# Two-stage hybrid encoder step on one core: input weights by groups in a shared home, loads moved ahead, queries split early, output products two tiles behind

## The chip, the cores and the metric

One core of one Trainium2 chip runs the whole program. The metric is the device time of one execution in microseconds; the kernel before took 1875.71 us (median of 3 runs, 1874.71 to 1877.98). The engines are TensorE (PE), VectorE (DVE), ScalarE (ACT), GpSimd (POOL) and SyncE (SP), which issues nearly all transfers.

## The reference

One layer of a hybrid encoder over 2048 new prompt rows and 32 rows of a running stream with 1024 cached rows. Cut to what matters:

```python
def _layer(x, ...):
    h = _rmsnorm(x, g_pre)
    proj = jnp.einsum('bld,de->ble', h, w_in)
    u_a, gate_a, q, k, v, qi, ki, wi, gate_b = jnp.split(proj, _SPLITS, axis=-1)
    y_a, new_pool = _pool_mixer(u_a, pool_hist, pos0, w_pool, pool_scale)
    ...
    y_b = _dsa_attention(q, qi, wi, k_all, v_all, ki_all, pos0, rel_bias)
    mixed = jnp.concatenate([y_a * jax.nn.silu(gate_a), y_b * jax.nn.silu(gate_b)], axis=-1)
    out = jnp.einsum('ble,ed->bld', mixed, w_out)
    return x + _rmsnorm(out, g_post), k, v, ki, new_pool
```

The pool mixer takes means over trailing windows of 2 to 16 rows and a small matrix per group. The attention scores all visible keys with a small indexer (8 heads of 32), keeps the 256 best per query, and does softmax attention over them (8 query heads, 2 key heads, 64 wide) with a bias by distance. Everything is float32.

## The kernel before, in words

The rows are 17 tiles of 128: 16 of the prompt, and tile 16 (`ST`) with the 32 stream rows. There are two program blocks, with a barrier between them that waits for all stores of the first.

**The first block** (`phase1`) follows one list of steps, made by `phase1_steps`; each engine walks the list and does its own part of each step, in that order. Steps: `N` norms a tile of x, `H` transposes it into `hT`, `TM` projects one tile to keys, values and indexer parts, `GB`, `Q`, `GA`, `U` project a block of up to four tiles (`BLOCKS`) to 128 columns each of the attention gate, the queries, the pool gate and the pool input, four groups of each; `TR` transposes keys and indexer queries; `PD` and `PL` are the pool branch; `I` are the indexer's scores, spread between the projections' matmuls; `SL`, `SP`, `SM` search the 256th best score of tiles 2 to 5; `NP` writes the last pool rows. Projections of kind `TM`, `H`, `Q` and `U` share banks 0 and 1 in turn (`fa_full`, `fa_free`), gates use bank 2, the pool and transposes bank 3, each reused when it is freed. The whole of `w_in` stands in `W` and is scaled by `g_pre` in two halves by VectorE, the second at the first `TM` step. Queries, gates, pool output and scores go to scratch in HBM. The exponentials of the bias table stand in `G` (8 partitions); ScalarE issues their write to `bias_scratch`, repeated for 128 partitions, at the first `TR` step, and SyncE waits for it (`bias_out`) at the block's end.

**The second block** (`phase2`) has steps t. In step t TensorE does the logits and weighted values of tile t (`A`: four matmuls into a bank and one on `E` two jobs later), the plain logits whose maxima tile t+1 needs (`M`), and the output product of tile t-1 (`O`: two halves of eight matmuls, four on `ma`, the gated pool output, four on `yT`, the gated attention output, all in one bank). ScalarE does the exponentials and, for tile t+3, the first 16 rounds of the search on `S`; VectorE rounds 16 to 25 for tile t+2, the maxima, the reciprocals of the sums and the post-norm; GpSimd multiplies by the bias `EB`, by the reciprocal and the gate, and adds the residual. The series are merged by position with `in_order`:

```python
        before = t - 1 if 0 <= t - 1 < NT else None
        ...
                        ([("M", *m) for m in maxima_of(t + 1)], 0.08, 0.78),
                        (outs[:4], 0.04, 0.3), (outs[4:8], 0.42, 0.62), (outs[8:], 0.68, 0.98))
```

The search of ScalarE runs in steps 3 to 13, that of VectorE in steps 4 to 14. Queries come back from HBM as `q`; ScalarE rounds them to `qh` (`high`), GpSimd makes `ql = q - qh` (`low`). SyncE issues in order: q(0), `EB` (3 MB), q(1), mask 2, `wout` (4 MB), `gpost`, three rows of `S`; then per step t the gate, the mask of tile t+3 (only for tiles 3 to 5, once tile t's logits are done), `S`, `ma`, q(t+2), the result and x. `vx` (values) comes over ScalarE's queue. The first output product waits for `wout` and `ma` and stands in TensorE's order at the beginning of step 1.

## Time and profile before

| what | value |
|---|---|
| median of 3 runs | 1875.71 us (1874.71 to 1877.98) |
| profiled execution, own time | 1873.14 us |
| its span | 1871.3 us |
| TensorE, VectorE, ScalarE, GpSimd busy | 87%, 67%, 48%, 23% |
| mean granted clock of TensorE | 0.945 |
| moved by DMA | 107.39 MB, 57 GB/s over the span |

The busy share is a mean over stages with different limits, so the stretches below say more than it. The span runs from the first to the last instruction; the execution's own time has some 2 us more around it. The first block ends and the second begins near 878 us.

### The profile page before, as it was taken

The numbers are of one execution on the slowest core, as the hardware profiler recorded it, in microseconds if no ns is written. First come the engines' busy times: TensorE is split into PE (matmuls) and PEld (weight loads), VectorE is DVE, ScalarE is ACT, GpSimd is POOL, SyncE is SP. The second block draws the span as 40 slices with busy tenths as digits, with TensorE's granted clock in tenths as the row PEclk, the third lists the DMA queues.
The fourth block names the chain that finished last, engine by engine and source line by source line (L and its number), as shares of the span: only waits on it lengthen the run. The fifth ranks groups of instructions, "written<-read, shape, count | busy, mean of one in ns | idle before, by whom it ended". The sixth has DMA issues, their size and how long they took to land.

```text
span 1871.3 us, 17741 instructions
## 1 busy us (share of the span) xinstructions
PE 1619.6 (87%) x5191; PEld 892.3 (48%) x5191; DVE 1246.7 (67%) x3000; ACT 905.4 (48%) x1681; POOL 437.2 (23%) x341
## 2 busy tenths in 40 slices
PE   2999899979888798886487899899999999999996
PEld 1545555545444577664243444444444444454542
DVE  3212656677676865764233899999999999885412
ACT  2112223233323334542127899888888887633331
POOL 0000100010000101001243454434433334332342
PEclk9999899999999899988598899999999999999998
DMA  8350201020111011003712221112210110101000
GB/s 318 63 73 30 70 34 40 34 77 33 37 49 44 35 42 36 30 35 92 232 38 94 74 68 61 41 46 65 67 40 29 58 40 6 42 4 46 29 29 17
DMA packets 85587, 107.39 MB, mean 57 GB/s; under 512 B 17158, under 2 KB 64838, under 8 KB 85363
## 3 DMA queue, kind: packets, MB, share of 16 engines
q1 hardware_dynamic: 80330, 101.54, 16.3%
q10 hardware_dynamic: 5160, 4.71, 2.1%
q8 instruction: 42, 0.69, 0.2%
q14 instruction: 55, 0.44, 0.1%
HBM read 67.15 MB, written 39.09 MB: 57 GB/s over the span
## 4 chain that ended last, share of the span: by engine, by line
PE 22%; DVE 19%; issue 5%; ACT 3%; POOL 2%; DMA 1%; SPq 1%; POOLq 0%; DVEq 0%; ACTq 0%
PE wide L1521 7%; PE wide L1506 6%; DVE above L306 6%; DVE max_junk L1584 3%; DVE den L1599 2%; PE bank L1486 2%; PE bank L1487 2%; PE bank L1488 2%; POOL E L1365 2%; PE bank L1491 2%; PE bank L1473 1%; DVE S L340 1%; ACT act_junk L1415 1%; DMA q<-q_scratch 1%; DVE reach L344 1%
## 5 line engine op out<-in xcount | busy, mean ns | idle before, releaser
L785 PE MATMUL bank<-hT,W 128*128 128x512 f32 (+2 forms) x1280 | 490.2, 526 | 1.5 <-ACT kq L699 1.0
L1365 POOL TENSOR_TENSOR E<-E,EB 128x512 f32<-128x512 f32 x174 | 255.9, 1474 | 465.5 <-ACT E L1448 465.2
L785 PEld LDWEIGHTS bank<-hT,W 128*128 128x128 f32 x1280 | 243.9, 197 | 173.8 <-issue 150.7
L1448 ACT ACTIVATE E<-bank 128x512 f32<-128x512 f32 x290 | 171.7, 592 | 259.0 <-PE bank L1491 258.1
L1506 PE MATMUL wide<-E,vx 128*128 128x512 f32 x544 | 285.2, 606 | 4.0 <-POOL E L1365 4.0
L1415 ACT ACTIVATE act_junk<-S,minus_cand 128x1152 bf16<-128x1152 f32 (+9 forms) x165 | 246.3, 1493 | 2.4
L765 ACT ACTIVATE relu<-wide 128x1024 f32<-128x1024 f32 (+7 forms) x192 | 153.3, 803 | 184.5 <-PE wide L800 129.2
L1045 DVE SCALAR_TENSOR_TENSOR S<-relu,wi,S 128x1024 f32<-128x1024 f32 (+7 forms) x168 | 170.0, 1012 | 81.8 <-ACT relu L765 74.3
L1584 DVE CUSTOM_DVE_ANT_0 max_junk<-bank,mask 128x512 bf16<-128x512 f32 (+3 forms) x230 | 136.7, 613 | 103.7 <-PE bank L1473 78.3
L306 DVE TENSOR_SCALAR_CACHE_REDUCE above<-S,search 128x1152 bf16<-128x1152 f32 (+9 forms) x110 | 188.2, 1711 | 0.8
L1473 PE MATMUL bank<-k,qh 128*128 128x512 f32 (+3 forms) x214 | 143.5, 688 | 40.6 <-DVE mxp L1584 25.6
L1521 PE MATMUL wide<-wout,ma 128*128 128x512 f32 x272 | 145.6, 629 | 24.3 <-ACT osb L1441 17.0
L1486 PE MATMUL bank<-qh,k 128*128 128x512 f32 x272 | 158.4, 582 | 4.7 <-issue 2.6
L1521 PE MATMUL wide<-wout,yT 128*128 128x512 f32 x272 | 142.6, 622 | 15.4 <-POOL yT L1327 15.4
L638 POOL TENSOR_TENSOR win<-U 128x512 f32<-128x512 f32 (+11 forms) x20 | 19.0, 951 | 580.5 <-ACT U L717 580.5
L800 PE MATMUL wide<-kiT,qiT 96*128 96x512 f32 (+3 forms) x304 | 138.0, 525 | 16.2 <-ACT relu L765 16.2
L785 PE MATMUL bank<-W,hT 128*128 128x296 f32 (+1 forms) x544 | 146.2, 409 | 2.5 <-ACT hT L686 2.5
L1506 PEld LDWEIGHTS wide<-E,vx 128*128 128x128 f32 x544 | 105.0, 194 | 47.0 <-POOL E L1365 7.9
L785 PEld LDWEIGHTS bank<-W,hT 128*128 128x128 f32 x544 | 105.7, 197 | 31.1 <-issue 7.6
L1488 PE MATMUL bank<-identb,mask 128*128 128x512 bf16 x290 | 115.4, 398 | 0.0
L1491 PE MATMUL bank<-shift,onesb 128*128 128x512 bf16 x290 | 112.5, 388 | 0.0
L1487 PE MATMUL bank<-ql,k 128*128 128x512 f32 x272 | 109.6, 403 | 0.0
(183 smaller groups left out, 2128.7 us busy)
## 6 DMA issues: line engine op xcount, KB each, us to landing
q<-q_scratch SPq DMA_DIRECT2D x68, 128.0 KB, 2.9
xs<-x_prompt SPq DMA_DIRECT2D x16, 512.0 KB, 4.2
xr<-x_prompt SPq DMA_DIRECT2D x16, 512.0 KB, 5.3
y_prompt<-osb SPq DMA_DIRECT2D x16, 512.0 KB, 3.6
W<-w_in SPq DMA_DIRECT2D x8, 768.0 KB, 17.5
s_scratch<-S SPq DMA_DIRECT2D x11, 512.0 KB, 2.6
gb<-gb_scratch SPq DMA_DIRECT2D x17, 256.0 KB, 5.5
ma<-ma_scratch SPq DMA_DIRECT2D x17, 256.0 KB, 4.8
```

Source lines behind the costliest of these rows:

```text
L306: dve.tensor_scalar((B.above, B.reach)[i][:, 0:s.shape[1]], s, B.cand[:, i:i + 1], None, ALU.is_ge, ALU.add, accum_out=B.cnt[:, i:i + 1]). ...
L765: act.activation(relu[:, k % 2, 0:b - a], wide[k % 2][:, 0:b - a], ACT.Relu)\
L785: mm = pe.matmul(out, stationary(c), moving(c), start=(c == 0), stop=(c == DC - 1))
L1045: dve.scalar_tensor_tensor(row, relu[:, k % 2, 0:b - a], w, row, ALU.mult, ALU.add)\
L1365: pool.tensor_tensor(E[:, k % 4], E[:, k % 4], EB[:, kv * GRP:(kv + 1) * GRP, off:off + P], ALU.mult)\
L1415: act.activation(act_junk[:, 0:w], S[:, sslot(u), 0:w], ACT.Sign, bias=minus_cand[:, u % 2:u % 2 + 1], accum_out=act_sum[:])\
L1448: act.activation(E[:, k % 4], banks[2 + k % 2][:].rearrange("p (j n) -> p j n", j=GRP), ACT.Exp).then_inc(fl_free, 1)
L1473: pe.matmul(max_banks[k % 3][:, 0:b - a], qh[:, t % 2, kv, j, :], keys[:, a:b], start=True, stop=True)\
L1486: pe.matmul(bank, keys, qh[:, t % 2, kv], start=True, stop=False)
L1506: pe.matmul(wide[0][:, kv * 512:(kv + 1) * 512], values[:, kt, kv:kv + 2, :].rearrange("p a d -> p (a d)"), E[:, k % 4].rearrange("p j n - ...
L1521: mm = pe.matmul(wide[1][:, 0:512], stat, wout[:, c, i * 512:(i + 1) * 512], start=(c == 0), stop=(c == DC - 1))
L1584: dve.tensor_tensor_reduce(junk[:, k % 2, 0:b - a], max_banks[k % 3][:, 0:b - a], mask[:, t % 3, a:b], 1.0, LEAST, ALU.add, ALU.max, mxp[: ...
```

## The change

The weights of the input projection lie in HBM by groups now, each group of 128 columns (512 KB) contiguous by partition, and the eight parts of the token projection apart. In SBUF all lie in one tile `home`, which both blocks share; parts of it are reused in the second block as `EB`, one row of `S`, `wout`, `vx` and `ma` (`homes`). What it does:

1. Token projection 0 comes right behind tile 0's transposes, x tiles 1 to 3 are loaded between the weights, and VectorE scales groups one by one (`WT`, `WG`) ahead of their use.
2. `G` is no tile of its own; the exponentials stand in `sga`, and the first `GA` step of ScalarE waits for `bias_out`.
3. The last block of tiles projects `U` and `GA` first, `GB` and `Q` last, and as groups of weights are done with, SyncE loads `EB`, `vx`, `S` of tile 6 and half of `wout` over them (`early_loads`). `NP` moves there too.
4. Queries are split in the first block: ScalarE writes the high part, VectorE the low part (and frees the bank), two stores. `high` and `low` of the second block go; SyncE loads `qh` (three buffers) and `ql` (two).
5. Output products, their reading and the post-norm stand one step later (`t - 2`, `t - 3`), in other positions, and there is one step more.

```diff
+BASE = {"GB": C_GB, "Q": C_Q, "GA": C_GA, "U": C_U}
+FIRST_ORDER = [(kind, g) for g in range(4) for kind in ("GB", "Q", "GA", "U")]
+LAST_ORDER = [(kind, g) for g in range(4) for kind in ("U", "GA")] + [(kind, g) for g in range(4) for kind in ("GB", "Q")]
+GROUP = DC * P
+TMW = C_GB - C_K
...
-    steps = [("N", 0), ("N", 1), ("N", 2)]
+    steps = [("N", 0), ("WT",), ("N", 1), ("N", 2)]
+    unscaled = list(FIRST_ORDER)
...
+                    if b == 0 and j == 0:
+                        project(("TM", 0), 0)
...
+            if t:
+                project(("TM", t), 1 + sum(taking))
+                pool_part()
...
+                scale(2)
...
+        home = sb(ctx, "home", [P, 16 * GROUP + DC * TMW], F32)
...
+    EB = home[:, 0:6 * GROUP].rearrange("p (h n) -> p h n", h=NH)
+    S0 = home[:, 6 * GROUP:8 * GROUP]
+    wout = home[:, 8 * GROUP:16 * GROUP].rearrange("p (c n) -> p c n", c=DC)
+    vx = home[:, 16 * GROUP:16 * GROUP + NPT * 3 * HD].rearrange("p (j a d) -> p j a d", j=NPT, a=3)
+    ma = home[:, 16 * GROUP + NPT * 3 * HD:16 * GROUP + NPT * 3 * HD + 2 * NG * P]\
+        .rearrange("p (i g n) -> p i g n", i=2, g=NG)
+    return EB, S0, wout, vx, ma
...
-        G = sb(st, "G", [NH, GLEN], F32)
+        G = sga[:].rearrange("p a n -> p (a n)")[0:NH, 0:GLEN]
...
+                load_x(0, order[0])
                 sp.dma_start(gpre[:], A["g_pre"]).then_inc(gpre_in, 16)
                 sp.dma_start(onehot, A["bucket_onehot"]).then_inc(bias_in, 16)
                 sp.dma_start(relb[:], A["rel_bias"]).then_inc(bias_in, 16)
-                w_rows = A["w_in"][0].rearrange("(c p) n -> c p n", p=P)
                 for c in range(DC):
-                    sp.dma_start(W[:, c, C_K:COLS], w_rows[c, :, C_K:COLS]).then_inc(wa_in[c], 16)
-                for c in range(DC):
-                    sp.dma_start(W[:, c, 0:C_K], w_rows[c, :, 0:C_K]).then_inc(wb_in[c], 16)
+                    if c == 2:
+                        load_x(1, order[1])
+                    sp.dma_start(WT[:, c, :], A["w_in"][:, 16 * GROUP + c * TMW:16 * GROUP + (c + 1) * TMW])\
+                      .then_inc(wt_in[c], 16)
+                load_x(2, order[2])
+                for k, part in enumerate(FIRST_ORDER):
+                    if k == 2:
+                        load_x(3, order[3])
+                    i = LAST_ORDER.index(part)
+                    sp.dma_start(home[:, i * GROUP:(i + 1) * GROUP], A["w_in"][:, i * GROUP:(i + 1) * GROUP])\
+                      .then_inc(wg_in[k], 16)
...
+                    if s == ("GB", last_block, 0):
+                        sp.wait_ge(fa_full, fa["U", last_block, 2] + 1)
+                        sp.wait_ge(fg_full, fg["GA", last_block, 2] + 1)
+                        sp.wait_ge(bias_out, 16)
+                        sp.dma_start(EB, bass.AP(g_dram.tensor, P - 1, [[GLEN - 1, P], [P * GLEN, NH], [1, BIAS_W]]))\
+                          .then_inc(loaded["eb_in"], 16)
+                    elif s == ("GB", last_block, 1):
+                        sp.wait_ge(fa_full, fa["TM", ST, 1] + 1)
+                        for i in range(2):
+                            sp.wait_ge(kq_out[i], 48 * len(range(i, NT, 2)))
+                        for kv in range(NKV):
+                            sp.dma_start(vx[:, :, 2 * kv, :],
+                                         A["new_v_prompt"][0, 0, :, kv].rearrange("(j p) d -> p j d", p=P))\
+                              .then_inc(loaded["v_in"], 16)
+                    elif s == ("Q", last_block, 1):
+                        sp.wait_ge(fa_full, fa["U", last_block, 3] + 1)
+                        sp.wait_ge(fg_full, fg["GA", last_block, 3] + 1)
+                        n = key_tiles(EARLY[-1] + 1) * P
+                        for i in range(2):
+                            sp.wait_ge(s_out[i], stores_of(i, chunks_to(EARLY[-1] + 1)))
+                        sp.dma_start(S0[:, 0:n], s_dram[EARLY[-1] + 1, :, 0:n]).then_inc(loaded["S_in0"], 16)
+                    elif s == ("Q", last_block, 2):
+                        sp.wait_ge(fa_full, fa["Q", last_block, 1] + 1)
+                        sp.wait_ge(fg_full, fg["GB", last_block, 1] + 1)
+                        sp.dma_start(home[:, 8 * GROUP:12 * GROUP], A["w_out"][:, 0:4 * GROUP])\
+                          .then_inc(loaded["wout_in"], 16)
...
+                def turn(k):
+
+                    if k - 1 in low_parts:
+                        act.wait_ge(fa_free, k)
...
-                        act.activation(qst[:, n % 2, 0:T], banks[k % 2][:, 0:T], ACT.Copy, scale=ATTN_SCALE)\
-                           .then_inc(fa_free, 1)
+                        act.activation(qst[:, n % 2, 0:T].bitcast(F32R), banks[k % 2][:, 0:T], ACT.Copy, scale=ATTN_SCALE)\
+                           .then_inc(q_high, 1)
...
+                            if m == 0:
+                                act.wait_ge(bias_out, 16)
...
+                    elif s[0] == "WG":
+                        k = scaled_at[s[1:]]
+                        group = WG[s[1:]]
+                        dve.wait_ge(wg_in[k - 1], 16)
+                        dve.tensor_tensor(group, group, gpre[:].rearrange("p (c n) -> p c n", n=1)
+                                          .broadcast_to([P, DC, P]), ALU.mult).then_inc(wg_scaled, 1)
...
+                    elif s[0] == "Q":
+                        k, n_q, T = fa[s], q_slot[s], width(s[1])
+                        dve.wait_ge(q_high, n_q + 1)
+                        if n_q:
+                            dve.wait_ge(qlow_out, 16 * n_q)
+                        dve.scalar_tensor_tensor(qlow[:, 0:T], banks[k % 2][:, 0:T], ATTN_SCALE,
+                                                 qst[:, n_q % 2, 0:T], ALU.mult, ALU.subtract).then_inc(fa_free, 1)
...
-        before = t - 1 if 0 <= t - 1 < NT else None
+        before = t - 2 if 0 <= t - 2 < NT else None
         outs = [("O", before, i, c) for i in range(2) for c in range(DC)]
         outs = outs if before is not None else []
         return in_order(([("A", *j) for j in jobs(t)], 0.0, 1.0),
                         ([("M", *m) for m in maxima_of(t + 1)], 0.08, 0.78),
-                        (outs[:4], 0.04, 0.3), (outs[4:8], 0.42, 0.62), (outs[8:], 0.68, 0.98))
+                        (outs[:8], 0.04, 0.46), (outs[8:], 0.54, 0.98))
...
-                        ([("P", t - 2)] if 0 <= t - 2 < NT else [], 0.5, 0.5),
+                        ([("P", t - 3)] if 0 <= t - 3 < NT else [], 0.5, 0.5),
...
-                        ([("Y", t - 1, 0)] if 0 <= t - 1 < NT else [], 0.64, 0.64),
-                        ([("Y", t - 1, 1)] if 0 <= t - 1 < NT else [], 1.0, 1.0))
+                        ([("Y", t - 2, 0)] if 0 <= t - 2 < NT else [], 0.5, 0.5),
+                        ([("Y", t - 2, 1)] if 0 <= t - 2 < NT else [], 1.0, 1.0))
...
+                def load_high(t):
+                    if t < NT:
+                        if t >= 3:
+                            sp.wait_ge(fl_full, last_fl(t - 3) + 1)
+                        load_q_tile(sp, qh[:, t % 3].bitcast(F32), q_dram[0], t, qh_in[t % 3])
+
+                def load_low(t):
+                    if t < NT:
+                        if t >= 2:
+                            sp.wait_ge(fl_full, last_fl(t - 2) + 1)
+                        load_q_tile(sp, ql[:, t % 2].bitcast(F32), q_dram[1], t, ql_in[t % 2])
+
+                load_high(0)
+                load_low(0)
+                load_high(1)
+                load_low(1)
                 load_mask(2)
-                sp.dma_start(wout[:], A["w_out"][0].rearrange("(c p) n -> p c n", p=P)).then_inc(wout_in, 16)
-                sp.dma_start(gpost[:], A["g_post"].broadcast_to([P, D])).then_inc(wout_in, 16)
-                for t in range(FIRST, FIRST + 3):
-                    load_S(t)
-
-                for t in range(NT + 2):
+                sp.dma_start(home[:, 12 * GROUP:16 * GROUP], A["w_out"][:, 4 * GROUP:8 * GROUP]).then_inc(wout_in, 16)
+                load_high(2)
+
+                for t in range(NT + 3):
...
+                    if t >= 1:
+                        load_high(t + 2)
+                        load_low(t + 1)
+                    if t == 1:
+                        sp.dma_start(gpost[:], A["g_post"].broadcast_to([P, D])).then_inc(gpost_in, 16)
+                        load_S(FIRST + 1)
+                        load_S(FIRST + 2)
...
-                def low(t):
-                    pool.wait_ge(q_split, 2 * t + 1)
-                    if t >= 2:
-                        pool.wait_ge(fl_full, last_fl(t - 2) + 1)
-                    pool.tensor_tensor(ql[:, t % 2], q[:], qh[:, t % 2].bitcast(F32), ALU.subtract)\
-                        .then_inc(q_split, 1)
...
-                def high(t):
-                    act.wait_ge(q_in, 64 * (t + 1))
-                    if t >= 2:
-                        act.wait_ge(fl_full, last_fl(t - 2) + 1)
-                    act.activation(qh[:, t % 2], q[:], ACT.Copy).then_inc(q_split, 1)
```

How it moves instructions. First TensorE at the beginning of the program; `xs` is x normed, `W` and `home` the weights. Before:

```order
L818 MATMUL bank<-identf,xs 128x128 x32
L785 MATMUL bank<-W,hT 128x256 x8
L785 MATMUL bank<-W,hT 128x296 x8
L785 MATMUL bank<-hT,W 128x512 x8
L860 MATMUL bank<-identf,kparts 128x128 x2
L862 MATMUL bank<-identf,ks 96x128
L785 MATMUL bank<-hT,W 128x512 x8
```

Now:

```order
L923 MATMUL bank<-identf,xs 128x128 x8
L890 MATMUL bank<-home,hT 128x256 x8
L890 MATMUL bank<-home,hT 128x296 x8
L923 MATMUL bank<-identf,xs 128x128 x24
L890 MATMUL bank<-hT,home 128x512 x8
L964 MATMUL bank<-identf,kparts 128x128 x2
L966 MATMUL bank<-identf,ks 96x128
```

The token projection (256 and 296 columns) of tile 0 stands ahead of the transposes of tiles 1 to 3.

ScalarE from the first gate to the first U copy, with the semaphores waited for (`gst`, `sga` gates, `qiT` transposed indexer queries). Before:

```order
L733 ACTIVATE gst<-bank 128x512 [waits fg_full]
L670 DMA bias_scratch<-G 1024x1x895 [waits g_exp]
L744 ACTIVATE k_0<-bank 128x128 [waits fd_full]
L744 ACTIVATE k_1<-bank 128x128
L748 ACTIVATE kiT<-bank 96x128
L678 ACTIVATE junk,ss<-xs 128x1024 [waits ss_done,x_in1]
L706 ACTIVATE qst<-bank 128x512 [waits fa_full]
L738 ACTIVATE qiT<-bank 96x512 [waits fd_full]
L733 ACTIVATE sga<-bank 128x512 [waits fg_full]
L738 ACTIVATE qiT<-bank 96x512 [waits fd_full]
L717 ACTIVATE U<-bank 128x512 [waits fa_full]
```

Now:

```order
L838 ACTIVATE gst<-bank 128x512 [waits fg_full]
L769 DMA bias_scratch<-sga 1024x1x895 [waits g_exp]
L849 ACTIVATE k_0<-bank 128x128 [waits fd_full]
L849 ACTIVATE k_1<-bank 128x128
L853 ACTIVATE kiT<-bank 96x128
L777 ACTIVATE junk,ss<-xs 128x1024 [waits ss_done,x_in1]
L808 ACTIVATE qst<-bank 128x512 [waits fa_full]
L843 ACTIVATE qiT<-bank 96x512 [waits fd_full]
L838 ACTIVATE sga<-bank 128x512 [waits bias_out,fg_full]
L843 ACTIVATE qiT<-bank 96x512 [waits fd_full]
L820 ACTIVATE U<-bank 128x512 [waits fa_full,fa_free]
```

The order is the same, but the `sga` gate now waits (`bias_out`) for the landing of the write that is issued seven rows above it, and the U copy for `fa_free`, VectorE's release of the query bank.

SyncE in the second block from the first gate load on (`ma` is `home` now). Before:

```order
L1274 DMA gb<-gb_scratch 128x4x128
L1248 DMA mask<-mask_scratch 128x512 [waits fl_full]
L1282 DMA ma<-ma_scratch 128x4x128
L1257 DMA q<-q_scratch 64x4x128 [waits q_split]
L1257 DMA q<-q_scratch 64x4x128 x3
L1274 DMA gb<-gb_scratch 128x4x128
L1248 DMA mask<-mask_scratch 128x640 [waits fl_full]
L1282 DMA ma<-ma_scratch 128x4x128
L1257 DMA q<-q_scratch 64x4x128 [waits q_split]
L1257 DMA q<-q_scratch 64x4x128 x3
```

Now:

```order
L1380 DMA gb<-gb_scratch 128x4x128
L1354 DMA mask<-mask_scratch 128x512 [waits fl_full]
L1380 DMA gb<-gb_scratch 128x4x128
L1354 DMA mask<-mask_scratch 128x640 [waits fl_full]
L390 DMA qh<-q_high_scratch 64x4x128 [waits fl_full]
L390 DMA qh<-q_high_scratch 64x4x128 x3
L390 DMA ql<-q_low_scratch 64x4x128 [waits fl_full]
L390 DMA ql<-q_low_scratch 64x4x128 x3
L1387 DMA gpost<-g_post 128x1024
L1347 DMA S<-s_scratch 128x1024
L1347 DMA S<-s_scratch 128x1152
L1396 DMA home<-ma_scratch 128x4x128
```

The queries of tile 3 and the low part of tile 2 stand behind the mask of 640 columns (tile 4), and `ma` behind them.

On TensorE at the very end, behind the last weighted values, stood one output product, of tile 16 (16 matmuls of 512 columns, eight for each half); now two stand back to back there, of tiles 15 and 16.

## Rows read from the trace of the kernel before

**Rows 1.** Busy time by stretch: start:end, length, each engine, TensorE's clock, DMA share, GB/s.

```profile
200.00:860.00 660.00, 576.98 (x2033) 372.42 (x2032) 456.05 (x1142) 234.11 (x407) 43.53 (x55) 0.93 0.13 44
883.00:919.00 36.00, 12.66 (x30) 6.75 (x30) 8.28 (x50) 3.19 (x4) 7.20 (x4) 0.50 1.09 340
920.00:925.00 5.00, 4.53 (x8) 1.76 (x7) 1.13 (x4) 2.61 (x4) 1.26 (x1) 0.59 0.02 7
1000.00:1120.00 120.00, 103.97 (x294) 49.73 (x293) 97.16 (x263) 109.01 (x237) 56.69 (x39) 0.91 0.23 71
1120.00:1620.00 500.00, 458.01 (x1428) 225.24 (x1428) 475.98 (x1010) 417.20 (x760) 197.41 (x123) 0.98 0.14 46
1700.00:1837.00 137.00, 136.27 (x436) 67.11 (x435) 41.82 (x102) 43.78 (x79) 52.42 (x37) 1.00 0.07 22
```

**Rows 2.** Timeline, start: time, duration, engine, line, tiles, shapes, count, [idle <-releaser].

```profile
8.69 1.87 PE L805 MATMUL bank<-relu,relb 32*8 32x512 f32 x2 [8.69 <-DMA relb<-rel_bias]
...
18.63 1.94 PE L818 MATMUL bank<-identf,xs 128*128 128x128 f32 x8 [6.79 <-DVE xs L930]
...
23.97 5.55 DVE L910 TENSOR_SCALAR W<-W,gpre 128x1064 f32<-128x1064 f32 x8
...
40.96 1.06 ACT L678 ACTIVATE junk<-xs 128x1024 bf16<-128x1024 f32 x1 [19.75 <-DMA xs<-x_prompt]
...
47.79 7.68 PE L785 MATMUL bank<-W,hT 128*128 128x256 f32 x32 [0.78 <-ACT hT L686]
55.31 7.03 PE L785 MATMUL bank<-hT,W 128*128 128x512 f32 x16
```

**Rows 3.** Timeline, the write of the bias table and token projection 1.

```profile
62.38 1.28 ACTq L670 DMA_DIRECT2D bias_scratch<-G  x1
...
83.98 4.36 PE L785 MATMUL bank<-W,hT 128*128 128x256 f32 x19
```

**Rows 4.** DMA queues, 55 to 160 us: packets, MB, share of 16 engines.

```profile
q10 hardware_dynamic: 1032, 3.67, 32.6%
```

**Rows 5.** Busy time by stretch, around the write of the bias table.

```profile
64.00:140.00 76.00, 73.58 (x217) 38.76 (x216) 13.29 (x50) 11.77 (x29) 3.95 (x7) 1.00 0.51 69
142.00:143.00 1.00, 1.00 (x4) 0.46 (x3) 0.83 (x6) 0.00 (x0) 0.00 (x0) 1.00 0.06 16
```

**Rows 6.** Timeline, end of the first block and opening of the second.

```profile
867.68 2.35 PE L785 MATMUL bank<-hT,W 128*128 128x288 f32 x9
...
878.61 2.58 SPq L1257 DMA_DIRECT2D q<-q_scratch  x4
...
888.27 1.06 ACT L1375 ACTIVATE qh<-q 128x1024 fp32r<-128x1024 f32 x1 [17.74 <-DMA q<-q_scratch]
...
894.16 0.76 PE L1486 MATMUL bank<-qh,k 128*128 128x512 f32 x1 [2.11 <-DVE shift L1594]
...
919.29 2.04 PE L1521 MATMUL wide<-wout,ma 128*128 128x512 f32 x2 [7.22 <-DMA ma<-ma_scratch]
```

**Rows 7.** DMA issues: tiles, count, KB each, median us from issue to landing.

```profile
q<-q_scratch SPq DMA_DIRECT2D x68, 128.0 KB, 2.9
```

**Rows 8.** Groups of instructions: count, busy us, mean ns, idle before and releaser.

```profile
L996 DVE SCALAR_TENSOR_TENSOR gst<-gst,bank 128x512 f32<-128x512 f32 (+2 forms) x20 | 11.7, 585 | 35.1 <-ACT gst L733 35.1
```

**Rows 9.** Timeline, first logits of tiles 2, 3, 4 and mask 5.

```profile
953.73 0.79 PE L1486 MATMUL bank<-qh,k 128*128 128x512 f32 x1
...
983.69 0.33 SPq L1248 DMA_DIRECT2D mask<-mask_scratch  x1
...
986.53 0.80 PE L1486 MATMUL bank<-qh,k 128*128 128x512 f32 x1
...
1031.62 0.80 PE L1486 MATMUL bank<-qh,k 128*128 128x512 f32 x1
```

**Rows 10.** Timeline, last output product.

```profile
1846.61 6.61 PE L1521 MATMUL wide<-wout,yT 128*128 128x512 f32 x8 [4.02 <-POOL yT L1327]
...
1854.49 3.70 PE L1521 MATMUL wide<-wout,ma 128*128 128x512 f32 x8 [1.27 <-ACT osb L1441]
```

242 lines of the change are left out of this document (121 added, 121 removed).

## The prediction

> **What bounds the kernel now.** I read the table of stretches first [rows 1]. From 200 to 860 us, the body of the first program block, TensorE works 577 of 660 us and VectorE 456: TensorE is the bound, with small holes. From 883 to 919 TensorE works 12.7 of 36 us at half clock while the DMA engines are full (share 1.09): the second block opens on transfers. From 1000 to 1120 ScalarE is 91% busy, from 1120 to 1620 VectorE 95%, from 1700 to 1837 TensorE 99%. So an edit pays in full at the start, at the change of blocks and in the last 170 us; in between, work taken from another engine pays little.
>
> At the start, the two table matmuls wait for the small bias table until 8.69, the first tile is transposed at 18.63, and the fourth x tile, queued behind all the weights, reaches ScalarE only at 40.96; the token projection starts at 47.79 and the first output group at 55.31 [rows 2]. Then ScalarE issues the write of the bias table at 62.38, and the second token projection begins at 83.98 [rows 3].
>
> **The start, earlier.** Ahead of the small table there is now one x tile, not three. I estimate that it lands 3.6 us earlier, so tile 0 is transposed at about 15. Scaling eight slices of 1064 columns took 5.55 us [rows 2]; 552 columns should take about 3.4. Token projection 0 then starts at 18.4; before it took 7.5 us (55.31 − 47.79). TensorE's clock is at its lower level that early (a 512-column pass took 0.93 us at 8.69 and 0.44 at 55.31 [rows 2]), so I give it 10 and it ends at 28.5. ScalarE then reads tile 3, and from that read to the end of all transposes took 6.8 us (40.96 to 47.79); the scaling of the first group, an estimated 1.2, fits beside it. The first group starts at **36** (bounds 33 and 40), 19.3 earlier. Later groups need 7 us of TensorE each [rows 2] and one scaling of about 1.2 us, which VectorE hides.
>
> **A new wait: the table's write.** The exponentials stand in `sga` now instead of a tile of their own, so the first GA gate on ScalarE waits for `bias_out`, the landing of the whole write. Before, nothing on an engine waited for it before the end of the block. How long does it take? Its queue moved 3.67 MB and took 32.6% of 16 engines over 105 us [rows 4]: 548 engine-us. The engines' share is 0.51 from 64 to 140 and 0.06 at 142 [rows 5]: it ran on half of the engines and ended at about 140.5, 78 us after its issue. With less company I take 74; the bounds are 548/8 and the issue's 1.3 [rows 3], 70, and 78.
> TensorE comes to it as follows. The write is issued 7.1 after the first group starts, and lands at +81. ScalarE then does gate, query transpose and U copy, three passes over 512 columns of about 0.6, so the U bank comes free at +83. TensorE has meanwhile done GA, U and the first half of token projection 1; its second half, which needs that bank, is ready at +32.5 (83.98 + 3.8 − 55.31). It stands for **50.6 us**, and everything behind it on all engines does. Net of the earlier start: +31.3.
> The Trainium skill ("DMA: Bandwidth & Descriptors", on why a DMA increments its semaphore by 16) says that the number of engines is the largest up to 16 that divides the slowest dimension of both patterns; here that is 8 heads, unchanged by the edit. By that rule the half share of the rows stays, and the wait with it; with all sixteen engines the sum would be the first rival's.
> After such a hole the clock is low: in the second block it was at half with a nearly idle TensorE, and in the 5 us after dense work began at 919.29 it came back (1.00 for a fifth of 920 to 925, which shows 0.59) [rows 1, 6]. Five us at half speed lose **2.5** (bounds 1 and 10).
>
> **The rest of the first block.** VectorE gets twenty passes that write the low part of the queries, each like the gates' 128x512 pass of 0.585 us [rows 8]: 12 us. It was 69% busy there [rows 1], so most lies in its idle time, but it now frees the query bank that ScalarE freed, and ScalarE's later frees wait their turn. Bounds 0 and 12; I take **4**, nearer to the idle-time row. In the last block U and GA come first, so pooling and new_pool no longer follow the last projection: it ended at 870.0 and the second block's queue began at 878.61 [rows 6]. Now only a query copy and two stores follow, about 4.2 us, but the matmuls and copies that move in front cost some 3 and the 3 MB, 1 MB and 2 MB loads push stores back: **−1.5** (−4 to +8). The second block begins 36.3 later, at about 915.
>
> **Opening of the second block.** Count from its first issue B = 878.61. Logits of tiles 0, 2, 3 and 4 began at B+15.6, +75.1, +107.9 and +153.0 [rows 6, 9]. With tables, values, half of the output weights and one score row already there, the four query loads (issued in 2.58) land 2.9 after the last [rows 6, 7]: maxima at B+5, logits 0 at +10, logits 1 at +19.5. With tile 2's maxima they need about 9 us of TensorE and end near +28.5. But SyncE reaches tile 2's low query only after tile 4's mask, which waits for the last logits of tile 1: the mask's issue (0.33 [rows 9]), two issues of four query parts (5.2) and the landing (2.9) later TensorE gets it, +37. Tile 2 took 32.8 with output 0 inside; the same again and SyncE's next such wait (mask 5, at 983.69 against 986.53) put logits 3 at **B+75**, 33 earlier (bounds 42, if neither wait bites, and 26, if the table of mixed outputs also comes late).
>
> **The middle and the end.** Steps 3 to 5 are ScalarE's (45.1 for step 3 [rows 9]); each loses a 1.06 us query copy [rows 6]: **−3** (0 to −5). VectorE's steps keep its work; GpSimd's subtraction hid there: **−2** (0 to −5). The end pays: output 15 is moved behind the last logits, where TensorE has no slack [rows 1]. Its 32 passes (16 took 7.03 [rows 2]) and two bank waits of 1.27 [rows 10] are 16.6; it fills the 4.0 us in which TensorE waited for yT, and the passes behind that wait, 6.61 for eight, go at full clock, 3.5. Net **+9.5** (6 to 12). Moving outputs two tiles behind only shifts them; it earns what it spares at the opening, counted above.
>
> **Sum:** +31.3 + 2.5 + 4 − 1.5 − 33 − 3 − 2 + 9.5 = **+7.8**. The profiled execution took 1873.1, so 1880.9 on its time; the median of the runs shown is 2.6 above it, 1875.7, and on that I forecast **1883.5 us**. A difference within 0.2%, 3.7 us, can't be told from none.
>
> **Rivals.**
> *The table's write is short (faster).* The new wait is the mechanism; its price falls if the write spreads over sixteen engines: 548/16 + 1.3 = 36, so it lands at +43 and TensorE stands 12.5, not 50.6: 38 less, 1845.5. It turns the sign once the write takes under 66 us. For it: other transfers were in the way. Against: the share near 0.5 in a quiet stretch. Chance 0.08.
> *The opening gives more (faster or same).* If the low query of tile 2 and 3 comes in time, or the clock rises early, logits 3 start at B+66, 9 earlier than I say, and the end costs 6: 1871. For it: TensorE, ScalarE and GpSimd have all lost a copy there. Against: SyncE works in order behind the mask. Chance 0.22.
> *Stores behind the early loads stall the last projections (slower).* Tables, values and weights go out between the query stores, whose single low buffer VectorE waits for; a load of 3 MB holds it up to 12 us, twice at most, with VectorE's 12 us on the path too: 1903. Chance 0.13.
> *The change doesn't do what it says:* outputs two behind may only move 14 us of work from a stage with holes to one with none. That is in the sum, not apart from it.
>
> **Numbers.** The forecast case, 1875 to 1893, has 0.5, of which 0.1 is within 0.2%; 0.07 is left for what I have not seen, spread evenly. Of the second rival 0.2 is faster and 0.02 within. So faster 0.08 + 0.2 + 0.03 = 0.31, same 0.1 + 0.02 + 0.03 = 0.15, slower 0.54. Range 1860 to 1900: it leaves out the first rival, half of the third and the tails of the unknown costs.
>
> **What would show it.** ScalarE's first `sga` pass ends an idle time of over 50 us, put down to the write or to nothing, and TensorE is still between about 68 and 119; first group near 36; first query load near 915; logits 3 some 75 us behind it; two outputs back to back at the end, with no wait for yT. I am wrong if TensorE has no hole before 130, if the first block ends before 900, or if the steps between 1120 and 1620 change by more than 1 us each.

## The result and the profile after

The changed kernel took 1890.14 us (median of 7 runs, 1885.86 to 1895.73) against 1875.4 for the kernel before (7 runs): ratio 1.0083, 95% interval 1.0062 to 1.0104. It is slower by 15 us; forecast were 8, in the range of 1860 to 1900. The profiled execution took 1886.35 us against 1873.14, so 13.2 us are to be found in the traces. All ratios and intervals in this document are of fast executions; this leaves out four of own_x's ten (1875.9 to 1877.8 us) and none of another kernel.

The stretches of [rows 1] and [rows 5] in the changed kernel (start:end, length, busy time and count of PE, PEld, DVE, ACT and POOL, granted clock, DMA share, GB/s):

```profile
64.00:140.00 76.00, 30.70 (x83) 16.82 (x84) 19.24 (x47) 6.60 (x15) 4.98 (x3) 0.70 0.41 72
200.00:860.00 660.00, 576.26 (x1989) 364.05 (x1988) 437.72 (x1138) 217.06 (x391) 47.75 (x61) 0.93 0.13 46
...
1120.00:1620.00 500.00, 462.66 (x1432) 228.37 (x1458) 478.25 (x1051) 421.35 (x781) 190.47 (x120) 0.99 0.18 57
1700.00:1837.00 137.00, 135.68 (x431) 67.41 (x438) 46.46 (x115) 42.42 (x76) 48.73 (x34) 1.00 0.08 25
```

From 64 to 140 TensorE works 30.7 us where it worked 73.6: the new wait is there. From 200 to 860, from 1120 to 1620 and from 1700 to 1837 the stretches read as before: TensorE, VectorE and TensorE again are the bounds.

The start, TensorE's part of the timeline (start, duration, engine, line, tiles, shape, count, and in brackets idle time and what ended it), to be laid beside [rows 2] and [rows 3]:

```profile
34.43 7.10 PE L890 MATMUL bank<-hT,home 128*128 128x512 f32 x16 [0.83 <-ACT hT L786]
...
89.83 1.09 PE L959 MATMUL bank<-identf,qs 128*96 128x128 f32 x4 [33.79 <-ACT qiT L843]
...
98.77 3.62 PE L890 MATMUL bank<-home,hT 128*128 128x256 f32 x16
120.65 5.81 PE L890 MATMUL bank<-home,hT 128*128 128x296 f32 x16 [18.26 <-ACT U L820]
```

The first output group starts at 34.43, where I had said 36. Then TensorE stands twice, 33.8 us until 89.83 and 18.3 us until 120.65. The issue of the write, in the timeline of all engines:

```profile
41.58 1.27 ACTq L769 DMA_DIRECT2D bias_scratch<-sga  x1
```

and ScalarE's own timeline:

```profile
87.66 1.06 ACT L777 ACTIVATE junk<-xs 128x1024 bf16<-128x1024 f32 x1 [44.17 <-DMA xs<-x_prompt]
...
119.03 0.60 ACT L838 ACTIVATE sga<-bank 128x512 f32<-128x512 f32 x1 [29.26 <-DMA bias_scratch<-sga]
```

The write of the bias table is issued at 41.58, and the first `sga` gate starts at 119.03, 77.5 us later. But the first hole belongs to something else: ScalarE waits 44 us for an x tile, and behind its norm stands the copy of the indexer queries for which TensorE waits.

The change of blocks and the opening, first SyncE's first load of the second block (before: [rows 6]):

```profile
927.90 2.57 SPq L390 DMA_DIRECT2D qh<-q_high_scratch  x4
```

and TensorE's first logits of tiles 0, 2 and 3 with the waits in front of them (before: [rows 6, 9]):

```profile
937.44 0.77 PE L1574 MATMUL bank<-qh,k 128*128 128x512 f32 x1 [2.11 <-DVE shift L1683]
...
968.48 0.79 PE L1574 MATMUL bank<-qh,k 128*128 128x512 f32 x1 [4.84 <-DMA ql<-q_low_scratch]
...
1009.98 0.79 PE L1574 MATMUL bank<-qh,k 128*128 128x512 f32 x1 [6.07 <-DMA ql<-q_low_scratch]
```

The second block begins 49.3 us later than before, and logits of tile 3 only 23.5 later. The end (before: [rows 10]):

```profile
1842.60 3.60 PE L1610 MATMUL wide<-home 128*128 128x512 f32 x8
...
1850.90 3.70 PE L1610 MATMUL wide<-home 128*128 128x512 f32 x8 [1.26 <-ACT osb L1531]
...
1859.39 3.67 PE L1610 MATMUL wide<-home 128*128 128x512 f32 x8 [1.36 <-ACT osb L1531]
...
1867.76 3.70 PE L1610 MATMUL wide<-home 128*128 128x512 f32 x8 [1.26 <-ACT osb L1531]
```

Output products 15 and 16 stand back to back (these are the rows of the gated pool output, one for each half), no wait for `yT` is left, and between the halves there are three waits of 1.3 us for a bank.

### The profile page after: what moved, and what is told of

It is laid out like the page before. It is cut to its first block, busy times and chain, and to the rows that moved or that the text cites. A ratio compares the mean times of both kernels' runs of the same rounds, so it can differ in the third digit from the quotient of the medians.

```text
span 1884.6 us, 17838 instructions
## 1 busy us (share of the span) xinstructions
PE 1613.6 (86%) x5144; PEld 890.1 (47%) x5191; DVE 1251.9 (66%) x3028; ACT 887.1 (47%) x1664; POOL 409.6 (22%) x324
## 4 chain that ended last, share of the span: by engine, by line
DVE 19%; PE 18%; issue 5%; ACT 3%; another core or an unknown queue 2%; SPq 1%; POOL 1%; DMA 1%; POOLq 0%; DVEq 0%; ACTq 0%
DVE above L329 7%; PE wide L1594 6%; PE wide L1610 5%; DVE max_junk L1673 3%; PE bank L1574 2%; PE bank L1575 2%; PE bank L1576 2%; ACT act_junk L1505 1%; POOL E L1467 1%; DVE den L1688 1%; PE bank L1579 1%; SPq L390 1%; PE bank L1561 1%; DVE reach L367 1%
## 5 line engine op out<-in xcount | busy, mean ns | idle before, releaser
L890 PE MATMUL bank<-hT,home 128*128 128x512 f32 (+2 forms) x1280 | 495.7, 531 | 5.0 <-DVE sga L1098 2.9
L1467 POOL TENSOR_TENSOR E<-E,home 128x512 f32<-128x512 f32 x174 | 261.8, 1508 | 480.1 <-ACT E L1538 479.8
L890 PEld LDWEIGHTS bank<-hT,home 128*128 128x128 f32 x1280 | 246.3, 199 | 180.2 <-issue 156.5
L1594 PE MATMUL wide<-E,home 128*128 128x512 f32 x544 | 285.0, 606 | 13.4 <-POOL E L1467 10.8
L1154 DVE SCALAR_TENSOR_TENSOR S<-relu,wi,S 128x1024 f32<-128x1024 f32 (+7 forms) x168 | 170.1, 1013 | 89.5 <-ACT relu L870 82.1
L890 PE MATMUL bank<-home,hT 128*128 128x296 f32 (+1 forms) x544 | 148.6, 413 | 21.3 <-ACT U L820 18.3
L1561 PE MATMUL bank<-k,qh 128*128 128x512 f32 (+3 forms) x214 | 139.5, 672 | 30.2 <-DVE mxp L1673 19.3
L1610 PE MATMUL wide<-home 128*128 128x512 f32 x272 | 141.9, 613 | 26.2 <-ACT osb L1531 22.4
L1505 ACT ACTIVATE act_junk<-S,minus_cand 128x1152 bf16<-128x1152 f32 (+5 forms) x105 | 155.4, 1480 | 1.4
L1610 PE MATMUL wide<-home,yT 128*128 128x512 f32 x272 | 137.5, 600 | 0.0
L890 PEld LDWEIGHTS bank<-home,hT 128*128 128x128 f32 x544 | 106.8, 199 | 50.7 <-ACT U L820 18.7
L329 DVE TENSOR_SCALAR_CACHE_REDUCE above<-S,search 128x1152 bf16<-128x1152 f32 (+5 forms) x70 | 118.6, 1694 | 0.5
```

Of the source, the lines that this page charges most:

```text
L329: dve.tensor_scalar((B.above, B.reach)[i][:, 0:s.shape[1]], s, B.cand[:, i:i + 1], None, ALU.is_ge, ALU.add, accum_out=B.cnt[:, i:i + 1]). ...
L890: mm = pe.matmul(out, stationary(c), moving(c), start=(c == 0), stop=(c == DC - 1))
L1154: dve.scalar_tensor_tensor(row, relu[:, k % 2, 0:b - a], w, row, ALU.mult, ALU.add)\
L1467: pool.tensor_tensor(E[:, k % 4], E[:, k % 4], EB[:, kv * GRP:(kv + 1) * GRP, off:off + P], ALU.mult)\
L1505: act.activation(act_junk[:, 0:w], S[sslot(u)][:, 0:w], ACT.Sign, bias=minus_cand[:, u % 2:u % 2 + 1], accum_out=act_sum[:])\
L1561: pe.matmul(max_banks[k % 3][:, 0:b - a], qh[:, t % 3, kv, j, :], keys[:, a:b], start=True, stop=True)\
```

## The ledger, term by term

Differences of the profiled executions, each from a pair of landmarks in the two timelines (end of ScalarE's first copy in token projection 2, end of its last copy of `U` in the fourth block of tiles, first load of the second block, starts of logits).

| term | forecast | measured |
|---|---|---|
| start and new wait, to token projection 2 | +33.8 | +34.9 (126.4 to 161.3) |
| up to the end of the fourth block of tiles | +4 | +1.5 (721.9 to 758.3, less 34.9) |
| last block of tiles | −1.5 | **+12.9** (878.6 to 927.9, less 36.4) |
| opening, to the logits of tile 3 | −33 | −25.8 (107.9 to 82.1 behind the first load) |
| steps 3 to 5 | −3 | −8.5 (135.3 to 126.8) |
| steps 6 to 15 | −2 | −11.6 (667.9 to 656.3) |
| from logits 16 to the last matmul | +9.5 | +9.9 (71.3 to 81.2) |
| sum | +7.8 | +13.3 |

## Experiments

Twelve kernels ran. Each was timed in turns with the kernel before on the same chip, so the ratio is the number to compare.

| kernel | median us | runs | ratio to before, 95% interval |
|---|---|---|---|
| changed kernel | 1890.1 | 1885.9 to 1895.7 | 1.0083 [1.0062, 1.0104] |
| own_tile | 1845.5 | 1834.6 to 1851.8 | 0.9821 [0.9776, 0.9865] |
| x_ahead | 1889.9 | 1887.4 to 1892.0 | 1.0075 [1.0059, 1.0091] |
| own_x | 1858.8 | 1847.6 to 1873.4 | 0.9921 [0.9886, 0.9957] |
| sixteen | 1857.7 | 1851.7 to 1863.8 | 0.9905 [0.9873, 0.9937] |
| pieces | 1838.6 | 1836.6 to 1839.8 | 0.9809 [0.9791, 0.9827] |
| eight_rows | 1834.7 | 1831.2 to 1838.7 | 0.9784 [0.9754, 0.9814] |
| loads_late | 1912.0 | 1910.9 to 1914.5 | 1.0203 [1.0184, 1.0223] |
| old_last | 1899.8 | 1895.0 to 1902.9 | 1.0134 [1.0110, 1.0159] |
| outs_one | 1910.7 | 1909.9 to 1912.9 | 1.0193 [1.0172, 1.0214] |
| queries_first | 1823.8 | 1818.7 to 1825.4 | 0.9721 [0.9697, 0.9746] |
| own_order | 1822.2 | 1821.5 to 1825.8 | 0.9721 [0.9699, 0.9743] |
| best | 1813.6 | 1810.8 to 1815.2 | 0.9670 [0.9648, 0.9692] |

One caution for reading them: executions with the same first block end it up to 6 us apart (the second block's first load is at 877.02 in pieces and at 871.68 in queries_first, which differ in the second block alone). So a term of the second block is read from landmarks counted from that load, not from the totals.

### The hole at the start: what is waited for?

**own_tile** takes the wait away by giving it nothing to protect:

```diff
-        G = sga[:].rearrange("p a n -> p (a n)")[0:NH, 0:GLEN]
+        G = sb(st, "G", [NH, GLEN], F32)
...
-                            if m == 0:
-                                act.wait_ge(bias_out, 16)
```

> The exponentials get a tile of their own and the first sga gate waits for nothing. In the changed kernel TensorE stands twice at the start: 33.8 us until 89.8, behind an x tile that took 31 us to land, and 18.3 us until 120.65, behind the write of the bias table. Theory 1 (my prediction: the write is the one cause, the x tile only fills time in which TensorE would have stood anyway): without the wait both holes go, 52 us, 1838. Theory 2 (two causes in a row: x tile 4 is issued at 57, behind the start of the write, and shares its engines whatever is waited for): the hole to about 90 stays, only 18 us go, 1872.

It took 1845.5 us, 28 under before and between the two expectations. Its timeline on TensorE:

```profile
50.24 7.03 PE L888 MATMUL bank<-hT,home 128*128 128x512 f32 x16
78.38 1.09 PE L957 MATMUL bank<-identf,qs 128*96 128x128 f32 x4 [21.10 <-ACT qiT L841]
```

The second hole is gone and the first is not: 21.1 us until 78.38. In this execution theory 2 is right in kind. It is off in size: the x tile landed 11 us earlier here (ScalarE has it at 76.2, not 87.66), and SyncE had come to it at 49.3, not 57.2, since two of the three stores ahead of it took 0.4 us each to issue and not 4.7. The four runs lie 17 us apart (1834.6 to 1851.8) and the profiled one, 1851.5, is near the long end. The shortest is shorter than any of pieces below, which has no hole at all, so in the short ones the first hole was perhaps gone too, as theory 1 had it; no trace of them was taken.

**x_ahead** removes the other cause alone; x tiles 4 to 6 are issued right behind the weights:

```diff
                       .then_inc(wg_in[k], 16)
+                for i in range(4, 7):
+                    load_x(i, order[i])
...
-                taken = 4
+                taken = 7
...
-                        if s[1] and taken < NT:
+                        if s[1] > 3 and taken < NT:
...
                             pool.wait_ge(blank_out, 64)
+                            pool.wait_ge(small_in, 48)
```

> The alias and its wait stay; x tiles 4 to 6 are issued ahead of the four scratch fills and of the stores of token projection 0, so they land before the write of the bias table begins. Theory 1 and theory 2 both: the first hole goes, and TensorE stands once instead, from about 68 until the write lands at 119: the second half of token projection 1 is again at about 120, 1890 within 3 us. Rival (the two holes add up): 34 us go, 1856.

Its timeline on TensorE:

```profile
64.72 3.62 PE L893 MATMUL bank<-home,hT 128*128 128x256 f32 x16
121.81 3.82 PE L893 MATMUL bank<-home,hT 128*128 128x296 f32 x7 [53.48 <-ACT U L823]
```

and on ScalarE:

```profile
120.19 0.60 ACT L841 ACTIVATE sga<-bank 128x512 f32<-128x512 f32 x1 [68.81 <-DMA bias_scratch<-sga]
```

As both theories said: 1889.9 us, one hole of 53.5 us in place of two of 33.8 and 18.3. ScalarE waits 68.8 us, and now the profile names the write alone. Two causes that end one behind the other don't add up, and removing the first of them is worth nothing.

**own_x** removes both, with the two diffs above.

> Both at once: tile of its own, and x tiles 4 to 6 ahead. Theory 2: no hole, the second half of token projection 1 at 67 to 70 instead of 120.65, and everything behind it 51 to 53 us earlier: 1838. Theory 1: the same as the tile alone. Rival (TensorE's clock or the second block's transfers give it back): over 1850.

The median is 1858.8 us (1847.6 to 1873.4), 31 under the changed kernel where I had expected 52. That is over the 1850 of the rival, but not by what the rival names: in the profiled execution logits of tile 3 start 81.6 us behind the second block's first load, as in the changed kernel (82.1). And it is slower than own_tile (ratio 0.992 against 0.982, with intervals apart), though it has one cause less. In the profiled execution (1852.75) the expected start is there, the copy of token projection 1 ends at 71.6 instead of 120.9, and then a third wait comes up (columns as above):

```profile
83.11 4.29 SPq L632 DMA_DIRECT2D new_v_prompt<-kq  x1
...
91.35 3.75 SPq L648 DMA_DIRECT2D gb_scratch<-gst  x1
97.20 0.75 DVE L1124 SCALAR_TENSOR_TENSOR gst<-bank,pscale,sga 128x512 f32<-128x512 f32 x1 [13.83 <-DMA gb_scratch<-gst]
...
98.00 0.69 PE L965 MATMUL bank<-identf,kparts 128*128 128x128 f32 x2 [15.13 <-DVE gst L1124]
```

TensorE waits 15.1 us for VectorE's pool output, VectorE 13.8 us for a buffer whose store (`gb_scratch`) has not landed, and SyncE, which issues a small store in 0.4 us when no long write is in flight, needs about 4 us for each here. Three of the six executions took 12 to 21 us more than this one; where, no trace shows. Both theories had looked at who waits for the write. What matters as much is who has a transfer in flight beside it.

**sixteen** keeps the alias and the wait and makes the write wide: the table of relative biases is copied to two columns per head, so the exponentials stand on 16 partitions, and the write has 16 rows of 64 copies.

```diff
-                        act.dma_start(g_dram, G.rearrange("h (a n) -> h a n", a=1).broadcast_to([NH, P, GLEN]))\
+                        act.dma_start(g_dram.rearrange("h (a p) n -> (h a) p n", a=2),
+                                      G.rearrange("h (a n) -> h a n", a=1).broadcast_to([2 * NH, P // 2, GLEN]))\
```

> The table stands on 16 partitions (each head twice), and its write has 16 rows of 64 copies instead of 8 rows of 128; the wait stays. If the half share of the DMA engines (0.5) came from the 8 rows: share near 1 during the write, which takes 36 us instead of 77 and lands at about 78; the x tile lands by then too, and token projection 1 is some 40 us earlier: 1850. If not (the write is limited otherwise): 1890.

The stretch of the write (columns as in the first fence of this part), the issue of it (KB, us to landing) and TensorE's one hole:

```profile
42.00:82.00 40.00, 16.14 (x43) 7.12 (x41) 0.69 (x1) 1.20 (x4) 0.00 (x0) 0.76 0.98 133
```

```profile
bias_scratch<-sga ACTq DMA_DIRECT2D x1, 3580.0 KB, 40.5
```

```profile
85.20 1.09 PE L964 MATMUL bank<-identf,qs 128*96 128x128 f32 x4 [27.05 <-ACT qiT L846]
```

The share of the DMA engines is 0.98 from 42 to 82, and the write lands 40.5 us after its issue; in the changed kernel the share was 0.50 from 110 to 115, when no compute engine worked, and it took 77.5. This is the rule that I drew on in the prediction (the Trainium skill, "DMA: Bandwidth & Descriptors", on why a DMA increments its semaphore by 16), and here a run shows it from both sides, 8 rows and 16. The kernel gained 32 us in the medians and 23 in the profiled executions, not 40. TensorE's hole is now all the x tile's, which is in flight beside the write and reaches ScalarE at 83.03, as the write ends.

**pieces** takes the crowd away: a tile of its own, 16 rows, and four quarters, issued at tiles 2 to 5.

```diff
-                    if s == ("TR", 0, 0):
+                    if s[0] == "TR" and s[2] == 0 and s[1] in (2, 3, 4, 5):
+                        part = 16 * (s[1] - 2)
                         act.wait_ge(g_exp, 2)
-                        act.dma_start(g_dram, G.rearrange("h (a n) -> h a n", a=1).broadcast_to([NH, P, GLEN]))\
+                        act.dma_start(g_dram.rearrange("h (a p) n -> (h a) p n", a=2)[:, part:part + 16],
+                                      G.rearrange("h (a n) -> h a n", a=1).broadcast_to([2 * NH, 16, GLEN]))\
                            .then_inc(bias_out, 16)
```

> Tile of its own for the table, on 16 partitions, and the write cut into four quarters of 16 rows, issued at tiles 2, 3, 4 and 5; nothing waits for them before the end of the block. Theory 2, widened (whatever is in flight beside the one long write, an x tile or a small store, is held up, and TensorE with it: own_x lost 15 us behind a gate's store): with no long write there is no hole at all, the second half of token projection 1 at 67 to 70, no wait of TensorE over 3 us before 150, and the kernel 51 to 54 us under the changed one: 1838. Rival (each quarter stalls its own tile): 1850 and over, with waits of 5 us and more at tiles 2 to 5.

TensorE's waits from 60 to 180 (releaser: total, times, longest):

```profile
PE bank L968 <- DVE gst L1130: 3.6, 3, 1.2
```

1838.6 us, as expected, and the runs lie within 3.2 us. TensorE waits 3.6 us in all there, and the copy of token projection 1 ends at 69.3.

**eight_rows** does the same with 8 rows of 32 copies, so that cutting and width come apart.

```diff
+                    if s[0] == "TR" and s[2] == 0 and s[1] in (2, 3, 4, 5):
+                        part = 32 * (s[1] - 2)
...
+                        act.dma_start(g_dram[:, part:part + 32],
+                                      G.rearrange("h (a n) -> h a n", a=1).broadcast_to([NH, 32, GLEN]))\
```

> As pieces, but the table stays on 8 partitions: four quarters of 8 rows at tiles 2 to 5, each on half of the engines. If it was the long crowd that stalled TensorE, cutting alone is enough: each quarter lasts some 18 us, and TensorE doesn't wait: 1838 to 1841. Rival (the half of the engines that are taken stall x tiles and stores at each of the four tiles): 5 to 15 us slower than pieces.

1834.7 us, with an interval that overlaps that of pieces. The cut and the later place together are enough (which of the two does it is not separated: no kernel has the whole write at a later tile, or the quarters at the old place); the width, worth 37 us of the write's length, is worth nothing once no one waits for it.

### The last block and the early loads

**loads_late** keeps the order of the last block, issues none of the early loads and puts them at the beginning of the second block: `EB` behind the first queries, values and the first half of the output weights behind mask 2, the score row behind the high part of tile 2.

```diff
                 def early_loads(s):
+                    return
...
                 load_low(0)
+                sp.dma_start(EB, bass.AP(g_dram.tensor, P - 1, [[GLEN - 1, P], [P * GLEN, NH], [1, BIAS_W]]))\
+                  .then_inc(eb_in, 16)
...
+                sp.dma_start(home[:, 8 * GROUP:12 * GROUP], A["w_out"][:, 0:4 * GROUP]).then_inc(wout_in, 16)
...
                 load_high(2)
+                load_S(FIRST)
```

> The changed kernel, order of the last block kept, but EB, vx, the first score row and the first half of the output weights are loaded at the beginning of the second block. Theory A (the early loads are what shortens the opening, and cost nothing where they stand): the first block ends as before at about 928, logits of tile 3 come some 107 us behind the second block's first load instead of 82: +25, 1915. Theory B (the early loads hold up the last stores, my third rival, and that is why the first block ended 13 us later than I said): it ends 8 to 13 us earlier, and the total is 1902 to 1907.

1912.0 us, 22 over the changed kernel. The first block ends at 933.62, not earlier. Of that, 4.3 us are there already at token projection 1 (its first copy ends at 125.2, not 120.9). From the last copy of the keys (857.4 against 850.7) to the second block's first load it is 76.2 us against 77.2. So the early loads cost the last block 1 us, theory B falls, and with it my third rival. Logits of tile 3 start 102.2 us behind the first load instead of 82.1. TensorE's waits in the opening (total, times, longest), here, up to 1000, which leaves out a second wait of 5.6 us for a low query ahead of logits 3:

```profile
PE bank L1569 <- DMA qh<-q_high_scratch: 18.9, 2, 10.2
PE wide L1569 <- DMA qh<-q_high_scratch: 9.2, 1, 9.2
PE bank L1582 <- DMA ql<-q_low_scratch: 4.7, 1, 4.7
```

and in the changed kernel, up to 1012:

```profile
PE bank L1574 <- DMA ql<-q_low_scratch: 10.9, 2, 6.1
PE bank L1561 <- DMA qh<-q_high_scratch: 10.4, 2, 9.8
```

The high parts of the queries, which now come behind up to 8 MB of other loads, cost 28.1 us of waiting in place of 10.4.

**old_last** is loads_late with the last block in the order of the first ones.

```diff
-        todo = [(k, b, g) for k, g in (LAST_ORDER if last else FIRST_ORDER)]
+        todo = [(k, b, g) for k, g in FIRST_ORDER]
...
-                if step == ("GB", len(BLOCKS) - 1, 0):
-                    steps += [("NP", 0), ("NP", 1)]
...
     spread(100)
+    steps += [("NP", 0), ("NP", 1)]
     pool_part()
```

> As loads_late, and the last block of tiles in the order of the first ones (GB, Q, GA, U by group), as in the kernel before. Theory A (the new order, with pooling and new_pool on the transposes' bank in between, is what makes the last block 13 us longer): it takes 157 us again, 12 less than in loads_late: 1903. Rival (it is the split of the queries, which stays): no difference to loads_late.

1899.8 us, 12 less than loads_late: theory A. From the last copy of `U` of the fourth block to the second block's first load, in loads_late:

```profile
766.80:933.60 166.80, 136.88 (x556) 103.14 (x555) 103.87 (x168) 71.66 (x111) 13.69 (x15) 0.89 0.11 40
```

and here:

```profile
765.60:921.80 156.20, 130.88 (x555) 99.82 (x554) 103.66 (x168) 70.96 (x110) 12.63 (x15) 0.92 0.12 43
```

The stretch is 10.6 us shorter: the same matmuls take 6 us less (the clock is 0.92, not 0.89), and TensorE idles 4.6 us less. Where TensorE waits in the last block of the changed kernel:

```profile
PE bank L964 <- DVE gst L1123: 10.2, 2, 6.5
PE bank L987 <- DVE gst L1123: 4.8, 1, 4.8
PE bank L959 <- DVE gst L1123: 4.3, 1, 4.3
```

and in that of the kernel before:

```profile
PE bank L855 <- DVE gst L1014: 6.5, 1, 6.5
...
PE bank L860 <- DVE gst L1014: 4.6, 1, 4.6
```

All are waits for bank 3, shared by pooling, the pool's last rows and the transposes. VectorE frees it only when it has done the scores ahead of it in its own list. Before, two transposes waited 11.1 us in all. Now the pool parts come in every second step, and so do the transposes' waits; with the transposes of new_pool, moved from the tail into the middle, it is 19.3 us. loads_late and old_last, which differ in the order alone, show the same waits, 19.2 and 11.4 us; against that, the waits for the scores' `relu` are 1.0 us in the one and 5.6 in the other. So these waits account for the idle time; that the lower clock of the matmuls comes from them too is argued, not tried.

### Output products one behind

**outs_one** is the changed kernel with output products, their reading, the post-norm and their loads one tile behind, in the positions of the kernel before, and one step less.

```diff
-        before = t - 2 if 0 <= t - 2 < NT else None
+        before = t - 1 if 0 <= t - 1 < NT else None
...
-                        (outs[:8], 0.04, 0.46), (outs[8:], 0.54, 0.98))
+                        (outs[:4], 0.04, 0.3), (outs[4:8], 0.42, 0.62), (outs[8:], 0.68, 0.98))
...
-                        ([("P", t - 3)] if 0 <= t - 3 < NT else [], 0.5, 0.5),
+                        ([("P", t - 2)] if 0 <= t - 2 < NT else [], 0.5, 0.5),
```

> The changed kernel with the output products one tile behind the logits, in the positions of the kernel before. My sum: the end is 9.5 us shorter (one output product behind the last weighted values, not two), and output 0 stands in the step of tile 1 again, where it waits for its weights: the opening gives back 0 to 9. So 1881 to 1890, with logits of tile 16 up to 9 us later than 1793 and the time from them to the end 71 instead of 81. Rival (two tiles behind feeds the later steps too, in which TensorE waits for ScalarE or VectorE): steps 4 to 12 each 1 us longer, over 1892.

1910.7 us, 20.6 over the changed kernel. My sum missed it. The rival's "over 1892" holds as a number, but its mechanism, longer later steps, gives only 8.6 us; the bulk is 23.1 in the opening, where my sum had 0 to 9. By landmarks, against the changed kernel: first load to logits 3, 105.2 against 82.1 (+23.1); steps 3 to 5, 132.7 against 126.8 (+5.9); steps 6 to 15, 659.0 against 656.3 (+2.7); the end 70.1 against 81.2 (−11.1). The step of tile 1 alone is 44.0 us against 22.2. TensorE's waits in it:

```profile
PE wide L1610 <- POOL yT L1433: 7.2, 1, 7.2
PE wide L1610 <- DMA home<-ma_scratch: 5.1, 1, 5.1
...
PE bank L1574 <- DMA ql<-q_low_scratch: 1.9, 1, 1.9
```

and SyncE's timeline at its end:

```profile
988.36 0.33 SPq L1354 DMA_DIRECT2D mask<-mask_scratch  x1
988.73 2.49 SPq L390 DMA_DIRECT2D qh<-q_high_scratch  x4
```

Output 0 waits 5.1 us for the gated pool output and 7.2 us for `yT`, and its matmuls stand there too. The last logits of tile 1 stand behind it, mask 4 waits for them (it leaves at 988.36), and the queries of tile 3 stand behind the mask. Now put beside it loads_late, which has the outputs two behind but the loads late. Opening, from first load to logits 3:

| | loads late | loads early |
|---|---|---|
| outputs one behind | 107.9 (before) | 105.2 (outs_one) |
| outputs two behind | 102.2 (loads_late) | 82.1 (changed) |

Each edit alone gives 3 to 6 us, both together 26. The corner of the kernel before is not a pure one: there the queries are still split in the second block, and TensorE waits 19.4 us in the opening for ScalarE's rounded query. So the comparisons that hold are those with the changed kernel, where either edit taken back costs 20 to 23 us of the opening. As long as output 0 stands in the step of tile 1, early loads only let TensorE reach a wait sooner, and as long as the queries come behind those megabytes, there is nothing to do in the place that the output has left.

### What the opening still waits for

**queries_first** is pieces with three lines moved:

```diff
-                    load_mask(t + 3)
                     if t >= 1:
                         load_high(t + 2)
                         load_low(t + 1)
+                    load_mask(t + 3)
```

> On top of pieces: in the second block SyncE issues the queries of tiles t+2 and t+1 ahead of the mask of tile t+3, which waits for the last logits of tile t. If that mask is what makes the low query of tile 2 late (TensorE waits 4.8 us for it, and again for that of tile 3): logits 2 start 4 to 5 us earlier, logits 3 some 8 to 11 earlier (B+71 to B+74 instead of B+82), and the kernel is 5 to 10 us under pieces: 1829 to 1834. Rival (the exponentials, the maxima and the clock at half speed set these steps, the query only comes last): under 2 us.

1823.8 us. Logits of tile 3 start 73.5 us behind the first load against 81.6 in pieces, and from the first load to logits 16 it is 12.6 us less. TensorE's first logits of tile 2 in pieces:

```profile
917.66 0.80 PE L1581 MATMUL bank<-qh,k 128*128 128x512 f32 x1 [6.01 <-DMA ql<-q_low_scratch]
```

the same here:

```profile
912.77 0.77 PE L1581 MATMUL bank<-qh,k 128*128 128x512 f32 x1 [2.22 <-issue]
```

and VectorE here, the passes that make the shift:

```profile
908.52 4.15 DVE L1690 TENSOR_SCALAR shift<-identb,nmax 128x128 bf16<-128x128 bf16 x8
```

The wait for the low query, 6.0 us, is gone, but logits 2 start no earlier: 22.2 us behind logits 1 in both. Now they wait for the shift, whose eight passes end at 912.67, 22.1 us behind logits 1. In pieces it was there 18.3 us behind logits 1 (913.77 against 895.50), 3.9 us ahead of the query, so the shift has become later. It needs the maxima of tile 2, and TensorE's first pass for them, the timeline here:

```profile
896.28 0.69 PE L1568 MATMUL bank<-k,qh 128*128 128x384 f32 x1 [2.75 <-DMA qh<-q_high_scratch]
```

stands 5.7 us behind logits 1, not 3.9, for it waits for the high query of tile 2, and the passes behind it take 0.63 us each where they took 0.40 in pieces. That the high query is late because the queries of tile 3 are now in flight beside it is likely, not shown. I had expected 4 to 5 us there and got none; the gain is in the next step (32.4 us against 41.0), where the low query of tile 3 had ended 6.5 us of waiting and nothing else was late.

**own_order** is pieces with the old order in the last block and the early loads kept: the home is laid out in that order too, so that the parts it frees first (GB and Q of group 0, and so on) are the ones under `EB`.

```diff
-LAST_ORDER = [(kind, g) for g in range(4) for kind in ("U", "GA")] + [(kind, g) for g in range(4) for kind in ("GB", "Q")]
+LAST_ORDER = FIRST_ORDER
...
-                    if s == ("GB", last_block, 0):
-                        sp.wait_ge(fa_full, fa["U", last_block, 2] + 1)
-                        sp.wait_ge(fg_full, fg["GA", last_block, 2] + 1)
+                    if s == ("GB", last_block, 2):
+                        sp.wait_ge(fa_full, fa["Q", last_block, 1] + 1)
+                        sp.wait_ge(fg_full, fg["GB", last_block, 1] + 1)
...
-                    elif s == ("Q", last_block, 2):
-                        sp.wait_ge(fa_full, fa["Q", last_block, 1] + 1)
-                        sp.wait_ge(fg_full, fg["GB", last_block, 1] + 1)
+                    elif s == ("Q", last_block, 3):
+                        sp.wait_ge(fa_full, fa["U", last_block, 2] + 1)
+                        sp.wait_ge(fg_full, fg["GA", last_block, 2] + 1)
```

(Values and the score row go at the third `Q`.)

> On top of pieces: the last block of tiles in the old order (GB, Q, GA, U by group), the home laid out in that order too, and the same early loads as each of its groups is done with. If the new order costs 12 us in the last block (as loads_late against old_last) and the early loads need only free groups, whichever they are: the first block ends 10 to 12 us earlier than in pieces, the opening is as in pieces, 1827. Rival (the loads now run beside the last stores of scores and gates and hold them up, or the opening finds them not landed): 1832 to 1840.

1822.2 us, 16 under pieces. The second block's first load is at 864.08 against 877.02 in pieces and 871.68 in queries_first, which share a first block, so 8 to 13 us earlier, and logits of tile 3 follow it by 84.4 us against 81.6. So the new order of the last block bought nothing: the early loads work with the old one.

**best** has both, with the two diffs above.

> pieces with both edits, the old order and the queries ahead of the masks. If the two gains lie in different places they add up: 1838.6 less 12 and less 5 to 10, 1817 to 1822. Rival (the steps behind are ScalarE's and take the second gain back): the same as own_order.

1813.6 us, ratio 0.967 [0.9648, 0.9692]: 60 us under the kernel before and some 77 under the changed one. The first load is at 864.33 and logits 3 at 73.9 behind it, so the two gains lie in different places and add up: against pieces the first load is 12.7 us earlier and logits 3 stand 7.7 us nearer to it. (The two medians, 16 and 15 under pieces, promise 31 and not the 25 measured; 5.3 of queries_first's are a first block that ended earlier without an edit.) The rival falls.

## Why the prediction was right, and where it was not

**The new wait** was right in place, size and sign, but not in its make-up: I had one hole from about 68 to 119 and a wait of over 50 us in front of the first `sga` pass, and there are two holes and a wait of 29.3. I gave the write 74 us from its issue and it took 77.5; I gave TensorE's hole 50.6 us and the two make 52.1. x_ahead shows the mechanism alone (one hole of 53.5). What I had not seen is that a second cause lies beneath it, the x tile behind SyncE's stores. I counted what the `sga` gate's wait holds up; I did not follow the x tiles through SyncE's order, in which token projection 0's stores now stand ahead of them, while the write that slows them starts 21 us earlier. In the kernel before, x tiles 4 to 6 went out at 36.9 to 47.0, ahead of the write at 62.38; the stores beside it were as slow as here (issues of 4.1 to 4.8 us from 92 to 115), but TensorE waited for none of them. own_tile shows what it leaves behind when the wait alone is gone: 21 us of standing.

**The rival of the short write** was near in its price, 38 us less by sixteen engines where sixteen gained 32 in the medians, but partly by luck: it left TensorE a hole of 12.5 us, and there are 27.05, the x tile's. It did not come true in the change because the slowest dimension is still the 8 heads.

**The last block** is the step that failed. I wrote −1.5 with bounds of −4 and +8, and it cost 12.9. My step counted what follows the last projection and let the matmuls that move in front cost "some 3". It did not follow bank 3, on which pool parts, new_pool and transposes wait for VectorE in turn. old_last measured that order: 12 us in the medians, 10.6 in the stretch itself. The cause I had named for a loss there, stores behind the early loads, measures 1 us in loads_late.

**The opening** was right in kind, and 7 us too good: logits 2 came at 40.6 behind the first load (37 forecast) and logits 3 at 82.1 (75). But step 3 then took 35.9 us where I had left it at 44, so logits 4 stand at 118.0, and my figures make it 119. What the ledger books as a loss in the opening and a gain in steps 3 to 5 is for the greater part one shift across its border. The wait behind the mask that I had named is real: queries_first takes it away and logits 3 come at 73.5, where I had given 66 for no such wait.

**The middle** was undersized: −20 where I had −5. Step 3 gives 9.2 of it, step 8 3.8 and step 10 5.6; the others change by up to 2.4 in both directions, and by as much as 2 between the changed kernel and pieces, which have the same second block. I had written that I am wrong if the steps between 1120 and 1620 change by more than 1 us each: steps 8 and 10 do, so VectorE's work did not fix them as I had taken it to. By outs_one, 9 of these 20 us belong to the outputs two behind (5.9 in steps 3 to 5, 2.7 later); the remaining 11 come from the rest of the change, of which the query copies that left ScalarE and GpSimd are the only work that went, but that was not tried alone.

**"Moving outputs two tiles behind only shifts them"** is the sentence that fell. It is worth 20.6 us in this kernel, the end's loss included: outs_one loses 23.1 us of the opening without it. I had put its opening's gain under the early loads, and loads_late shows that 20.1 us depend on those loads too. Both are necessary, and a term of a sum can't be given to one of them. **The end** was right, +9.9 for +9.5.

So the total was 5.5 us short in the profiled executions: 14.4 us too little in the last block and 7.2 in the opening, against 15.1 of gain in the middle that I had not counted; the other terms together are off by 1. That a sum with three terms wrong by 7 to 15 us comes within 5.5 is luck: the errors happened to have opposite signs.

**Two readings** of mine were wrong without moving the sum. I gave a gate's 128x512 pass 0.585 us, which is the mean over three shapes; the 128x512 pass alone takes 0.685, and my 12 us for twenty holds because the twenty new passes have the same mix. And I called TensorE's clock low at 8.69 by the length of a pass (0.93 us against 0.44); the trace shows a granted clock of 1.00 there, so the row alone doesn't say that it is the clock. Token projection 0 did take longer that early, 9.1 us for its 32 matmuls against 7.7, as I had allowed.

## What to carry to other kernels

When a buffer is laid on another one, ask how long the last reader of the old content takes, and if that is a transfer, what else is in flight beside it: a long transfer that nobody waits for still holds up the x tile and the small stores that somebody does wait for. Cut into pieces and placed where nothing was urgent, it cost TensorE nothing here, and its width no longer mattered. Of edits that open the same stage, try all combinations before pricing one, and when steps are put in a new order to free memory, ask first whether the memory could be laid out in the order that the steps already have.

## What I had not expected of the hardware

A SyncE issue that takes 0.4 us with nothing long in flight took some 4.5 us in most cases while the write was (not in all: the first after a pause, at 94.62, took 0.33 and the next 3.97). SyncE's queue in the changed kernel:

```profile
43.26 4.72 SPq L629 DMA_DIRECT2D new_k_prompt<-kq  x1
48.02 4.47 SPq L630 DMA_DIRECT2D new_v_prompt<-kq  x1
52.54 4.58 SPq L631 DMA_DIRECT2D new_kidx_prompt<-kq  x1
57.16 12.98 SPq L534 DMA_DIRECT2D xs<-x_prompt  x3
70.19 4.13 SPq L646 DMA_DIRECT2D gb_scratch<-gst  x1
```

Three small stores of 64 and 16 KB and three x tiles took 27 us to issue. How long the x tiles took to land (KB each, median us), in that stretch and over the whole kernel:

```profile
xs<-x_prompt SPq DMA_DIRECT2D x3, 512.0 KB, 31.4
```

and on the page:

```profile
xs<-x_prompt SPq DMA_DIRECT2D x16, 512.0 KB, 4.7
```

So a write that keeps the engines at a share of half is no half-open road: an x tile beside it took 6.7 times as long. Nor is it the long write alone that holds up issues: in pieces the second store behind three of the four quarters still took 4.7 us to issue, but TensorE did not wait for it. The spread of the executions may belong here too, 17 us in own_tile and 26 in own_x against 3 in pieces. Each was profiled once, so what differs from one execution to the next is not shown.
